# A two-layer block on one core: centred values, no last state, and another order in the second inverse

### What does this kernel compute?

```python
h = rms_norm_2(x, attn_norm_w)
proj = h @ w_in                       # 2048 x 6448
# rwkv7 mixer: 16 heads of 64
w = -jax.nn.softplus(-(w0 + jnp.tanh(wd) @ w_up)) - 0.5
y = rwkv7_recurrence(r, decay, k, v, -kk, kk * a)   # S = S*w + Sa b + v k ; y = S r
mean = jnp.mean(y, axis=-1, keepdims=True)          # per head
var = jnp.mean(jnp.square(y - mean), axis=-1, keepdims=True)
y = ((y - mean) * lax.rsqrt(var + RWKV_GN_EPS)).reshape(B, T, RWKV_DIM) * ln_w + ln_b
bonus = (jnp.sum(r * k * r_k, axis=-1, keepdims=True) * v).reshape(B, T, RWKV_DIM)
y_a = (y + bonus) * g
# gated delta rule, chunks of 64, 8 value heads of 128
sol = triangular_solve(L + eye, rhs, lower=True, unit_diagonal=True)
A_qk = jnp.einsum('bhnid,bhnjd->bhnij', q, k) * gamma
x = x + concat([y_a, y_b]) @ w_out
```

### What was edited?

The four chunks loaded ahead of the `n_sq` wait become six, and the narrow columns are loaded in two halves, around the seventh chunk. The transposes of the first mixer's values become matmuls with (identity - 1/64 per head), so that values come out centred per head; the group norm's mean is no longer taken, its squares are taken by ScalarE straight from PSUM, its gain is applied in the VectorE step that applies the deviation, and its bias is added to the bonus by GpSimd, which also adds the bonus. The last chunk of the scan no longer updates the state. In the second inverse the transpose of X is made by VectorE at each level but the last, where it is still a product; the products of queries and keys go ahead of the levels; the filler steps between the levels use other banks and another order. Two fillers of the first inverse move one level later.

```diff
+            def load_lora(p0, p1):
+                k = slice(4 * p0, 4 * p1)
+                sp.dma_start(w_lora[:, k, 0:288], w_in2[:, k, 3072:N_RWKV]).then_inc(S("lora_w_landed"), 16)
+                sp.dma_start(w_lora[:, k, 288:LC], w_in2[:, k, 6432:6448]).then_inc(S("lora_w_landed"), 16)
+
+            load(in2, 0, 0, 6)
             sp.wait_ge(n_sq, 16)
-            sp.dma_start(w_lora[:, :, 0:288], w_in2[:, :, 3072:N_RWKV]).then_inc(S("lora_w_landed"), 16)
-            sp.dma_start(w_lora[:, :, 288:LC], w_in2[:, :, 6432:6448]).then_inc(S("lora_w_landed"), 16)
-            load(in2, 0, 4)
+            load_lora(0, 2)
+            load(in2, 0, 6, 7)
+            load_lora(2, 4)
+            load(in2, 0, 7)
             load(in2, 1, 0, 5)
...
+            gp.wait_ge(*at_step("rk_sum"))
+            centre = head_ones
+            settle(gp.tensor_scalar(centre[:], centre[:], -1.0 / 64, None, ALU.mult))
+            gp.tensor_tensor(centre[:], centre[:], ident[:], ALU.add).then_inc(step("centre_made"), 1)
+            gp.wait_ge(*at_step("rw_bonus"))
             gp.wait_ge(chunks_used, in2.end)
+            c0 = col["rwkv_ln_b_2"]
+            settle(gp.tensor_tensor(bonus[:], rw_tmp[:], par1[:, c0:c0 + NT].unsqueeze(2).to_broadcast([P, NT, T]), ALU.add))
             for x in (x_r, xt_r):
                 last = gp.tensor_copy(x[:], bcc(chunk_eye, 32))
             last.then_inc(step("eyes_made"), 1)
...
+            gp.wait_ge(S("gd_xt_cleared"), 1)
+            for half in range(2):
+                n = slice(4 * half, 4 * half + 4)
+                gp.wait_ge(S("gn_m"), half + 1)
+                if half:
+                    gp.wait_ge(S("gn_b"), 1)
+                gp.tensor_tensor(y_rw[:, n, :], y_rw[:, n, :], bonus[:, n, :], ALU.add).then_inc(S("gn_b"), 1)
...
+                    if m == 3 and not cp:
+                        pe.wait_ge(*at_step("centre_made"))
                     for n in range(NT):
-                        last = tr(bank(2 * m + n // 4)[:, (n % 4) * P:(n % 4 + 1) * P], src[:, n, tk], ident[:])
+                        o = bank(2 * m + n // 4)[:, (n % 4) * P:(n % 4 + 1) * P]
+                        if m < 3:
+                            last = tr(o, src[:, n, tk], ident[:])
+                        else:
+                            last = mm(o, src[:, n, tk], head_ones[:], start=(n % 4 == 0), stop=True, skip_group_check=True)
                     last.then_inc(S("rw_tok"), 1)
...
+                elif k == 2:
+                    decay_rows(1)
...
-                elif k == 1:
-                    decay_rows(1)
-                elif k == 2:
+                elif k == 3:
...
             for cp in range(2):
+                if cp:
+                    pe.wait_ge(S("gd_n"), 2)
+                for b in (2 * cp, 2 * cp + 1):
+                    pe.wait_ge(S("inv_x_out"), 20 + b + 1)
+                    for n in range(8):
+                        for c in range(2):
+                            x = 8 * (b % 2) + n
+                            tp = slice(64 * c, 64 * c + 64)
+                            last = mm(bank(2 * cp + c)[hr(x), n * 64:(n + 1) * 64], at_tok[tp, cp, hc(x)], xt_r[tp, 16 * cp + x, :],
+                                      start=(n == 0), stop=True, skip_group_check=True)
+                last.then_inc(S("rw_wt"), 1)
+                if cp == 0:
+                    pe.wait_ge(S("inv_x_out"), 24)
                 for o in range(2):
                     last = of_chunks(bank(6 - 2 * cp + o), lambda r, u: xt_r[r, u, :], lambda r, u: z1[r, u, :], 8, 16 * cp + 8 * o)
...
+                if g < 3:
+                    for x in by_turns:
+                        n = x % 8
+                        mm(bank(2 + c)[hr(x), n * 64:(n + 1) * 64], kt_tok[tp, cp, hc(x)], v_tok2[tp, cp, hc(x)], start=(n == 0), stop=False,
+                           skip_group_check=True)
...
+                if g < 3:
+                    for x in by_turns:
+                        n = x % 8
+                        last = mm(bank(2 + c)[hr(x), n * 64:(n + 1) * 64], bt_tok[tp, cp, hc(x)], u_tok[tp, x * 64:(x + 1) * 64],
+                                  start=False, stop=True, skip_group_check=True)
+                    last.then_inc(S("rw_s_mm"), 1)
...
             def chunk_x(k, b):
                 pe.wait_ge(S("gd_z_out"), 2 * k + b + 1)
-                of_chunks(bank(4 + 2 * b), lambda r, u: xt_gc[r, u, :], lambda r, u: z_gc[r, u, :], 8, 8 * b)
-                of_chunks(bank(5 + 2 * b), lambda r, u: z_gc[r, u, :], lambda r, u: xt_gc[r, u, :], 8, 8 * b).then_inc(S("gd_x"), 1)
-
-            def mean_of(half):
+                pe.wait_ge(S("gd_xt_out"), 2 * k + b + 1)
+                last = of_chunks(bank(4 + 2 * b), lambda r, u: xt_gc[r, u, :], lambda r, u: z_gc[r, u, :], 8, 8 * b)
+                if k == 4:
+                    last = of_chunks(bank(b), lambda r, u: z_gc[r, u, :], lambda r, u: xt_gc[r, u, :], 8, 8 * b)
+                last.then_inc(S("gd_x"), 1)
...
             pe.wait_ge(S("gd_nt_out"), 4)
-            mean_of(0)
+            query_products()
+            pe.wait_ge(S("rw_y_out"), 8)
+            pe.wait_ge(S("rw_state"), 4)
             for k in range(5):
                 chunk_z(k, 0)
                 chunk_z(k, 1)
                 if k == 0:
-                    mean_of(1)
+                    variances()
                 elif k == 1:
-                    turn_v(2)
+                    query_decays()
+                    turn_v(1)
                 elif k == 2:
-                    turn_k(1)
-                elif k == 3:
-                    pe.wait_ge(S("gn_m"), 1)
-                    over_heads(2, head_rstd_r[UP, :], 4, 8).then_inc(step("gn_bc1"), 1)
+                    turn_v(3)
                 else:
-                    pe.wait_ge(S("gd_qg"), 1)
-                    for c in range(2):
-                        tk = slice(c * P, (c + 1) * P)
-                        for h in range(4):
-                            last = mm(bank(2 + c)[:, h * P:(h + 1) * P], cv[:, 4 + h, tk], cv[:, h, tk], start=(h == 0), stop=True,
-                                      skip_group_check=True)
-                    last.then_inc(step("gd_qk_gram"), 1)
+                    norm_rows(k - 3)
...
                 chunk_x(k, 0)
                 chunk_x(k, 1)
...
+                if k < 2:
+                    turn_v(2 * k)
+                elif k < 4:
+                    turn_k(k - 2)
...
-                A(y_rw[:, :, g * CH:(g + 1) * CH], bank(c).rearrange("p (k n) -> p k n", k=NT), ACT.Copy).then_inc(S("rw_y_out"), 1)
+                for f, y in ((ACT.Copy, y_rw), (ACT.Square, gn_sq)):
+                    A(y[:, :, g * CH:(g + 1) * CH], bank(c).rearrange("p (k n) -> p k n", k=NT), f).then_inc(S("rw_y_out"), 1)
...
-                if k >= 3:
-                    gd_lower(k - 3, 0, 4)
+                else:
+                    gd_lower(0, 0, 4)
                 inverse_x(k, 2)
+                if k == 4:
+                    gd_lower(0, 4, 8)
                 inverse_x(k, 3)
-                if k >= 3:
-                    gd_lower(k - 3, 4, 8)
+            gd_lower(1, 0, 8)
...
+            def chunk_turn(k, b):
+                u = slice(8 * b, 8 * b + 8)
+                dve.wait_ge(S("gd_x_out"), 2 * k + 2 + b + 1)
+                V.transpose(xt_gc[:, u, :], x_gc[:, u, :]).then_inc(S("gd_xt_out"), 1)
...
+                for n in range(4 * half, 4 * half + 4):
+                    spread = bank(5 + 2 * (n % 4 // 2))[:, (n % 2) * T:(n % 2 + 1) * T]
+                    last = V.scalar_tensor_tensor(y_rw[:, n, :], y_rw[:, n, :], pcol("rwkv_ln_w_2", n), spread, ALU.mult, ALU.mult)
+                last.then_inc(S("gn_m"), 1)
...
+            def chunk_x(k, b):
+                u = slice(8 * b, 8 * b + 8)
+                dve.wait_ge(S("gd_x"), 2 * k + b + 1)
+                for o, x in ((4 + 2 * b, x_gc), (b, xt_gc))[:2 if k == 4 else 1]:
+                    V.tensor_tensor(x[:, u, :], x[:, u, :], bank(o).rearrange("p (u n) -> p u n", u=8),
+                                    ALU.add).then_inc(S("gd_x_out" if x is x_gc else "gd_xt_out"), 1)
...
+            query_gram(0)
+            for k in range(5):
+                chunk_z(k, 0)
+                if k:
+                    chunk_turn(k - 1, 1)
+                chunk_z(k, 1)
+                if k == 0:
+                    query_gram(1).then_inc(S("gd_aqk"), 1)
+                    dve.wait_ge(*at_step("gn_var"))
+                    V.tensor_scalar(head_rstd[UP, :], bank(2)[UP, 0:T], 1.0 / 64, 64e-5, ALU.mult, ALU.add).then_inc(S("gn_mean_sq"), 1)
+                elif k == 2:
+                    dve.wait_ge(S("gn_root"), 1)
+                    inverse_rows(head_rstd, head_rstd_r).then_inc(S("gn_rows"), 1)
+                elif k == 4:
+                    normed(1)
+                chunk_x(k, 0)
+                chunk_x(k, 1)
+                if k == 3:
+                    normed(0)
+                if k < 4:
```

(142 more changed lines are left out.)

104 lines of the change are left out of this document (23 added, 81 removed), and 4 rows, old and new, of the table STEPS.

### Where does the old version spend its time?

The page is one execution under the profiler, slowest core; times in us unless marked ns, Lnnn a source line. Parts: engine busy times, 40 slices in busy tenths (PEclk is TensorE's granted clock), DMA queues, the critical chain, the costliest instruction groups (busy, mean ns, idle before and its releaser), DMA issues.

```text
span 2941.4 us, 41822 instructions
## 1 busy us (share of the span) xinstructions
PE 2876.3 (98%) x18274; PEld 2480.6 (84%) x18274; DVE 1600.7 (54%) x1325; ACT 1167.7 (40%) x958; POOL 58.6 (2%) x124
## 2 busy tenths in 40 slices
PE   8999999999999999999998999988899999999998
PEld 7999888888888888888888989988788888888887
DVE  5657555444554455444447657875555445544445
ACT  4345444334443333333335343423344343333333
POOL 0000000000000000002002000000000000000000
PEclk9999999999999999999999999999899999999999
DMA  6555555656555555555565445300255555655554
GB/s 216 163 164 180 161 168 189 197 187 195 186 190 186 185 191 191 188 186 192 194 209 171 158 132 170 101 4 32 86 167 191 186 187 189 195 185 186 198 189 171
DMA packets 257411, 501.12 MB, mean 170 GB/s; under 512 B 12256, under 2 KB 17707, under 8 KB 256891
## 3 DMA queue, kind: packets, MB, share of 16 engines
q1 hardware_dynamic: 257275, 499.06, 52.3%
HBM read 496.74 MB, written 2.10 MB: 170 GB/s over the span
## 4 chain that ended last, share of the span: by engine, by line
PE 94%; DVE 4%; ACT 1%; DMA 1%; issue 0%; SPq 0%; DVEq 0%; ACTq 0%
PE psum L696 23%; PE psum L698 23%; PE psum L697 23%; PE psum L681 5%; PE psum L683 5%; PE psum L684 5%; PE psum L1130 2%; DVE weight_lo L1899 1%; PE psum L747 1%; PE psum L1011 0%; PE psum L642 0%; DMA weight_raw<-in_w_in 0%; ACT weight_hi L1427 0%; PE psum L1017 0%; PE psum L1023 0%; PE psum L996 0%
## 5 line engine op out<-in xcount | busy, mean ns | idle before, releaser
L1899 DVE TENSOR_TENSOR weight_lo<-weight_raw,weight_hi 128x2048 fp32r<-128x2048 f32 x460 | 1054.0, 2292 | 1109.3 <-ACT weight_hi L1427 1108.7
L1427 ACT ACTIVATE weight_hi<-weight_raw 128x2048 fp32r<-128x2048 f32 x460 | 881.4, 1916 | 1509.8 <-PE psum L698 1211.7
L696 PE MATMUL psum<-weight_hi,h_both 128*128 128x512 f32 x1856 | 724.9, 391 | 0.0
L698 PE MATMUL psum<-weight_hi,h_both 128*128 128x512 f32 x1856 | 722.5, 389 | 0.0
L697 PE MATMUL psum<-weight_lo,h_both 128*128 128x512 f32 x1856 | 722.1, 389 | 0.0
L681 PE MATMUL psum<-h_both,weight_hi 128*128 128x256 f32 x1408 | 403.9, 287 | 18.4 <-DVE weight_lo L1899 18.3
L698 PEld LDWEIGHTS psum<-weight_hi,h_both 128*128 128x128 f32 x1856 | 348.3, 188 | 72.8
L697 PEld LDWEIGHTS psum<-weight_lo,h_both 128*128 128x128 f32 x1856 | 348.5, 188 | 71.4
L696 PEld LDWEIGHTS psum<-weight_hi,h_both 128*128 128x128 f32 x1856 | 348.4, 188 | 71.3
L683 PE MATMUL psum<-h_both,weight_lo 128*128 128x256 f32 x1408 | 400.6, 285 | 0.0
L684 PE MATMUL psum<-h_both,weight_hi 128*128 128x256 f32 x1408 | 400.4, 284 | 0.0
(11 more groups left out here) (525 smaller groups left out, 2228.5 us busy)
## 6 DMA issues: line engine op xcount, KB each, us to landing
weight_raw<-in_w_in SPq DMA_DIRECT2D x144, 1024.0 KB, 5.3
weight_raw<-in_w_ffn_in SPq DMA_DIRECT2D x88, 1024.0 KB, 5.0
weight_raw<-in_w_ffn_out SPq DMA_DIRECT2D x44, 1024.0 KB, 5.1
weight_raw<-in_ffn_w_gate SPq DMA_DIRECT2D x44, 1024.0 KB, 5.1
weight_raw<-in_ffn_w_up SPq DMA_DIRECT2D x44, 1024.0 KB, 5.2
weight_raw<-in_ffn_w_down SPq DMA_DIRECT2D x44, 1024.0 KB, 5.1
weight_raw<-in_w_out SPq DMA_DIRECT2D x32, 1024.0 KB, 5.1
weight_raw<-in_w_branch_rnn SPq DMA_DIRECT2D x8, 1024.0 KB, 5.1
```

Source lines behind the costliest of these rows:

```text
L696: mm(acc[:, t, :], xh[:, c], wh[:, k, :], start=(start and k == 0), stop=False, skip_group_check=True)
L698: last = mm(acc[:, t, :], xl[:, c], wh[:, k, :], start=False, stop=(stop and k == CK - 1), skip_group_check=True)
L1427: A(hi[j % g.hi][:], raw[j % g.ring][:], ACT.Copy).then_inc(hi_ready, 1)
L1899: V.tensor_tensor(lo[r][:], raw[r][:], hi[j % g.hi][:].bitcast(F32), ALU.subtract).then_inc(lo_ready, 1)
```

### What were the times without the change?

| what | value |
|---|---|
| median of three runs | 2945.02 us |
| profiled execution, its own time | 2943.11 us |
| span of its trace | 2941.4 us |
| TensorE matmul busy | 2876.3 us (98%) |
| VectorE busy | 1600.7 us (54%) |
| ScalarE busy | 1167.7 us (40%) |
| chain that ended last, by engine | TensorE 94%, VectorE 4%, ScalarE 1%, DMA 1% |

### Did it help?

Run time went down by 1.7%.

The changed kernel takes 2893.68 us (median of four runs, 2892.44 to 2895.75) against 2945.14 us (2941.74 to 2945.82): ratio 0.9828, 95% interval 0.9811 to 0.9845, so 51.5 us faster by the medians. The 4 us between the two figures are of the size of the spread between runs, given in brackets.

A forecast was written before the change was run, and what follows sets the result against it. Outside the mixers TensorE was taken as the limit, so only its idle time or removed work counts. From 2945 us, 8 (input projection), 20 (second inverse) and 4 (behind it) came off: 2913 us, range 2901 to 2925 us.

The forecast's parts named there:

- the two main places: Start of the second input projection and the second inverse, where TensorE idles or does removable work; 8 and 20 us forecast.
- Input projection: Start of the second input projection: TensorE's 11.7 us wait for a late chunk mostly goes; 8 us gained.
- The 3.7 us taken off the 11.7 us: Second input projection: narrow columns' second half may hold up the eighth chunk, VectorE's rescaling the sixth; 8 us counted.
- Second inverse: Second inverse: X products, the mean's products, centring waits and idle time go; together 20 us gained.
- The three terms named: Second inverse: X products 7.8 us, the mean's products about 4 us, idle time about 8 us.
- VectorE's transposes replace additions of like length: Second inverse: VectorE's new transposes take about as long as the additions they replace; no separate time counted.
- Behind the second inverse: VectorE's chain loses query masks and bonus addition, 4.7 us; TensorE's value products then limit the stretch, so 4 us counted.
- The missing state update and the moved fillers of the first inverse: Scan and first inverse: they give about 1 us more than centring costs; left out of the sum.
- Centring, put at perhaps 2 us: Group of value transposes, 5.5 us: centring matmuls in place of transposes lengthen it by perhaps 2 us.
- The way to be slower: GpSimd's additions and VectorE's denser list delay the first Gram step and every level; about 2953 us; chance of slower 0.03.

The follow-up runs named there:

- the run with plain turns: Changed kernel with the first mixer's values turned by plain transposes instead of centring matmuls, the mean of each head left out; 2893.21 us, ratio 0.9827.

### Why was the prediction right and wrong?

The forecast was 2913 us, 2901 to 2925 us; measured were 2893.68 us. The direction was right, and so were the two main places; a third, the first inverse, was named and left out of the sum. The sizes of the gains were too small, and the range did not hold the time.

The main cause of the outcome is in three places: the second inverse got 24.8 us shorter, the start of the second input projection 12.9 us, the first inverse 7.1 us. With the old order of the loads alone put back the changed kernel took 2906.41 us, 12.7 us more; with the matmul transposes alone put back in the second inverse 2900.29 us, 6.6 us more; with the first inverse alone in its old order 2897.93 us, 4.2 us more. What runs through all three places, and what the prediction priced nowhere though it quoted a clock of 0.87, is TensorE's granted clock: behind the waits that went, products had run at half clock, and that went too. With six waits of the kernel before filled by matmuls that nothing reads, and all else the same, it got 10.7 us faster, 7.4 us of it in the stretches with the fillers. The traces differ by 47.4 us where the forecast counted 32. About 10.7 us of the gain is products that came to run at the higher clock (2 us in the projection, 6.0 in the second inverse, 2.7 in the first), and the forecast had this at nothing.

- **Input projection: 8 us forecast, 12.9 us in the trace.** The mechanism was right: the chunk behind the narrow columns came too late. The 3.7 us taken off the 11.7 us for a held-up eighth chunk and for VectorE's rescaling did not come: only 0.8 us of waiting was left. Of the 12.9 us 10.9 are the wait (11.7 less 0.8); the other 2 us go with the clock, which stood at 0.69 in the 20 us around the wait and at 1.00 there after the change; the forecast had no term for it.
- **Second inverse: 20 us forecast, 24.8 us in the trace.** The three terms named were right to about 1 us: 7.8 us for the transposes' products (7.6 us of busy time came back when they alone were put back), about 4 us for the mean's products (3.9 us by the chain before, 1.99 and 1.92), 8 us of idle time (6.9 us: 9.2 less 2.3). The reason given for the last one, that levels no longer wait for a filler's bank, fits only 4.9 us of the waits before; the longest, 4.1 us, was for the rows of the deviation, and went because VectorE and the fillers were put in another order. The step that failed is the fourth term, which was missing: about 6.0 us of products that ran at half clock. Two pairs of Z products (the first product of a level) took 3.61 and 3.40 us where such a pair takes 2.01 us after the change, the query decays 3.78 and 1.98 us, the query products 3.23 and 1.98 us. Together 24.4 us. That it was the clock is shown by the fillers: with them in the kernel before, this stretch got 5.7 us shorter at a clock of 0.97 in place of 0.86. The 3.9 and the 6.9 us were read from the traces and not put back alone.
- **VectorE's transposes replace additions of like length:** right. The transposes take 0.70 us each, the additions in their place took 0.6 to 0.7 us, and the stretch is still bound by TensorE, busy 34.3 of 36.6 us.
- **Behind the second inverse: 4 us forecast, 5.9 us in the trace.** The query masks and the bonus addition left VectorE's chain as forecast. The lower blocks had stood at a clock of 0.71 and stand at 1.00 now. The value products do limit the rest of the stretch, as forecast, but partly at half clock: their first group took 5.44 us, and 3.81 us in another run in which the clock stayed up.
- **The missing state update and the moved fillers of the first inverse, put at about 1 us more than centring costs and left out:** this step failed. Together they gave 9.2 us, 4.4 us more than the 4.8 us that centring cost in the trace. The first inverse alone gave 7.1 us: idle time of TensorE from 4.9 to 0.5 us, and busy time from 56.5 to 53.8 us for as many products at a higher clock. The scan without its last state update gave 2.1 us.
- **Centring, put at perhaps 2 us:** mis-sized. The way to the first Gram mask got 4.8 us longer. A centring group takes 1.79 us at the full clock, where eight plain turns take about 0.9 us (5.46 us for 48), so two groups cost 1.8 us; the first group ran partly at half clock and took 3.17 us, 1.4 us more; and 1.4 us come from a VectorE copy which GpSimd's new bonus addition slows from 1.13 to 2.50 us; these are 4.6 of the 4.8 us. The clock fell there to 0.50 to 0.64 (windows of 3 us) in all four traces with the centring matmuls; with plain turns, behind the same wait of 2.8 us, it stayed at 1.00. So a wait alone did not always bring it down. With plain turns the first two parts went in the trace (3.4 us) and the slow copy stayed; in the time this was lost in the spread.
- **The way to be slower** (GpSimd's additions and VectorE's denser list hold up every level) did not happen at the levels: one copy was held up ahead of them, so that the first Gram mask came later, and all waits of TensorE for VectorE inside the second inverse come to 2.3 us, the longest 1.6 us for an addition that stood behind the reciprocal in VectorE's list.

The stages of the trace sum to 47.4 us, the medians differ by 51.5 us; the traced run of the changed kernel was the slowest of its four.

### What carries over to other kernels?

Price a wait of the matmul engine twice where its granted clock falls behind it: take the idle time, and from the same operation at both levels what the products after it lose. Look at the granted clock by windows of a few microseconds and not by slices of the span: a mean of 0.86 over 61 us hid stretches at 0.50. Where such a wait can't be removed, matmuls that nothing reads can be worth their place: six groups of them gave 7.4 us here, although one group of nine took 3.17 us where the wait had been 2.4 us.

### What did the runs show of the hardware?

GpSimd and VectorE held each other up on plain copies. Before the change nothing ran on GpSimd beside this 128x2048 VectorE copy (timeline: start, us, engine, line, operation); the GpSimd copies ran later:

```profile
1902.37 1.22 DVE L2505 COPY a_tilde_r<-kk 128x2048 f32<-128x2048 f32 x1
```

```profile
1907.05 1.90 POOL L620 COPY rw_x<-chunk_masks 128x2048 f32<-128x2048 f32 x1 [205.83 <-DVE bonus L2509]
```

After the change the VectorE copy lies beside GpSimd's addition and its first copy:

```profile
1889.47 2.58 DVE L2531 COPY a_tilde_r<-kk 128x2048 f32<-128x2048 f32 x1
```

```profile
1887.36 3.61 POOL L630 TENSOR_TENSOR bonus<-rw_scratch,par 128x2048 f32<-128x2048 f32 x1 [89.90 <-PE psum L703]
1891.03 2.77 POOL L632 COPY rw_x<-chunk_masks 128x2048 f32<-128x2048 f32 x1
```

The VectorE copy takes twice as long, and GpSimd's copy 2.77 in place of 1.90 us. In all five traces with GpSimd's addition there the VectorE copy took 2.58 us, in the two without it 1.22 us. It ends 1.08 us behind the end of that addition, about its length alone, as if it had stood still until then and not run slowly; no run tests this. The Trainium skill, "GPSIMD Engine Reference", section "1. Specifications", says that GpSimd's interfaces to SBUF are shared with VectorE; the trace agrees for this pair.

The granted clock can also fall where TensorE shows no idle time. In the run with plain turns, in a group of 256-column matmuls that are 128 and 32 rows deep by turns, ahead of the mixers:

```profile
1705.00:1710.00 5.00, 5.00 (x10) 0.50 0.00 0
1710.00:1715.00 5.00, 5.00 (x20) 0.50 0.01 3
1715.00:1720.00 5.00, 5.00 (x44) 1.00 0.01 2
```

The same matmuls ran at 1.00 in the trace of the whole change. By itself such a stretch costs about 5 us (10 us at half clock), and the projection ended 3.4 us later here. That is of the size of the spread between runs, so a difference of 3 us between two kernels of this length is better read from a stage of the trace than from four runs.
